# The modulation of a two-layer encoder, with w_mod as the stationary operand instead of the moving one

## The chip, the cores and the metric

The kernel runs on one core of one Trainium2 chip. The metric is the device time of one execution in microseconds (us). Three runs of the kernel before took 2306.74, 2308.64 and 2313.41 us; the median, 2308.64, is the time before.

## The reference, cut to what matters

Two sequences of 256 and 512 tokens, each with one conditioning vector `c`, go through two layers of width D = 1024. All is float32. Each layer begins with a modulation: six vectors of 1024 values per sequence, made from `c` by one matrix of 1024 x 6144, shift, scale and gate the layer's two halves.

```python
def trunk(x, c, w_mod, b_mod, ...):
    for i in range(DEPTH):                                  # DEPTH = 2
        mod = jax.nn.silu(c) @ w_mod[i] + b_mod[i]          # (1, 1024) @ (1024, 6144)
        sh1, sc1, g1, sh2, sc2, g2 = jnp.split(mod, 6, axis=-1)
        h = modulate(rmsnorm(x, norm1_g[i]), sh1, sc1)
        mix = even_mixer(h, ...) if i % 2 == 0 else odd_mixer(h, ...)
        x = x + g1[:, None, :] * mix
        h = modulate(rmsnorm(x, norm2_g[i]), sh2, sc2)
        x = x + g2[:, None, :] * swiglu(h, ffn_w_gu[i], ffn_w_down[i])
    return rmsnorm(x, final_g)
```

`even_mixer` (layer 0) holds a differential attention and a gated linear attention (GLA); `odd_mixer` (layer 1) holds an mLSTM. The change touches neither, but the modulation runs beside them.

## The kernel before, in words

The 768 tokens of both sequences are worked on together, features on the partitions. Weights come from memory in units of 1 MB, 1024 rows by 256 columns (`RAW`), into two buffers `raw[0]` and `raw[1]`. ScalarE copies a unit rounded to the faster float32r type (`w_hi`, line 1123), VectorE subtracts that from the unit (`w_lo`, line 1453), and TensorE multiplies both parts. SP issues all weight loads in one order; each waits until the buffer's unit before is split (`unit_split`). Every engine runs its own instruction list, and semaphores tie them; the order of work is written out by hand.

The modulation of both layers is 48 units of w_mod, `q` = 0 to 47; 8 give the first layer's first shift and scale (`moda`), the other 40 are spread. Of these 24 run one per iteration of the attention (`attention`, line 839 and on, on the TensorE side: scores of iteration it+2, one unit, transposes `turn_diff` at line 857, `values` at line 868), and 16 in the GLA stage, four in each of four combinations of direction and head pair (`gla`). An attention iteration has 256 keys (the first 8) or 512 (the other 16).

For a unit, `mod_rows` makes 8 products with `c` as the stationary operand (128x4, two conditioning vectors) and the unit as the moving one (256 columns), into one row tile of PSUM (line 669). Units for which `mod_plain` holds (even q, and the last 16) multiply plain float32, which the trace shows as two matmul records for each product; the others are split first, as weights are, and multiply float32r twice, by `c_split`. After each unit VectorE copies the row, 4x256, out of PSUM into `mod_row` (line 1478), and TensorE's next unit waits for that (`mod_taken`). After every four units TensorE turns the rows into columns with two products by the constant `pick` (`mod_turn`, line 642). `complete` (line 1483) adds the bias and makes the gains of the norms once in each of three stages.

The opening: SP loads c and then the first units; ScalarE's queue issues the loads of x (lines 1375, 1376). TensorE alternates a unit with the transposes of one feature tile of x (line 815). Then come the sums of squares (`norm_sums`: six products with a 128x128 plain float32 stationary and one moving column at lines 690 and 693), the broadcast of the reciprocal roots (line 702) and the first projection.

Of the kernel before, what the change touches and what calls it, by code (L numbers as in the profile page):

```python
# [22 lines left out]
P = 128  # L23
D = 1024
KD = D // P
DEPTH = 2
# [20 lines left out]
MOD_LATE = DEPTH * MOD_UNITS - 4 * 4  # L47
Y_PAIRS = (2, 3, 1, 0)
MOD_GROUP = 4
MOD_FIRST = 2 * D // UNIT  # L50


MODS_PER_COMBO = 4
assert MOD_FIRST == KD
MOD_STAGES = ((0, 0, MOD_FIRST), (0, MOD_FIRST, MOD_UNITS - MOD_FIRST), (1, 0, MOD_UNITS))
# [15 lines left out]
def mod_plain(q):  # L71


    return q % 2 == 0 or q >= MOD_LATE


def plan_units():
# [3 lines left out]
    def add(name, n, width, split=None):  # L81
        nonlocal u, s
        phases.append(Phase(name, u, n, s, width))
        u += n
        s += n if split is None else split

    add("moda", MOD_FIRST, RAW, sum(not mod_plain(q) for q in range(MOD_FIRST)))
    for l in range(DEPTH):
        if l % 2 == 0:
            add(f"aq{l}", 2, RAW)  # L90
            add(f"lowrank{l}", 1, KD * NARROW_E)
            for name, n in (("ak", 2), ("av", 2), ("bqk", 2), ("bvg", 4)):
                add(f"{name}{l}", n, RAW)

            add("modb", MOD_LATE - MOD_FIRST, RAW, sum(not mod_plain(q) for q in range(MOD_FIRST, MOD_LATE)))
# [12 lines left out]
def build(nc, w, outs):  # L108
# [6 lines left out]
    with ctx:  # L115
# [23 lines left out]
        w_lo = [own(f"w_lo{b}", [P, RAW], F32R) for b in range(2)]  # L139
# [23 lines left out]
        c_cols = own("c_cols", [P, KD, 4])  # L163
        c_split = own("c_split", [P, KD, 4], F32R)
        MR = 32 * (MOD_GROUP - 1) + 4
        pick = own("pick", [MR, MOD_GROUP, 2])
        F = region(ROW)
        mod_row = at("mod_row", F, [MR, 2, UNIT])
# [101 lines left out]
        late_mod_loaded = [sem(f"late_mod_loaded{b}") for b in range(4)]  # L270
# [3 lines left out]
        mod_taken = sem("mod_taken")  # L274
        mod_turned = sem("mod_turned")
# [5 lines left out]
        mod_zero = sem("mod_zero")  # L281
# [133 lines left out]
        def mod_phase(q):  # L415

            return by_name["moda"].u0 + q if q < MOD_FIRST else by_name["modb"].u0 + q - MOD_FIRST

# [12 lines left out]
        def mod_splits(q):  # L431

            ph = by_name["moda" if q < MOD_FIRST else "modb"]
            return ph.s0 + sum(not mod_plain(k) for k in range(0 if q < MOD_FIRST else MOD_FIRST, q + 1))
# [28 lines left out]
        def _(sp):  # L463
# [6 lines left out]
            def stream(name, parts):  # L470

                ph = by_name[name]
                for i, j in units(sp, ph.n):
                    b = (ph.u0 + j) % 2
                    sp.wait_ge(unit_split, ph.s0 + j - 1 + 2 * i)
# [28 lines left out]
            def load_mod(q, buffer, loaded):  # L504
                src = rows(w["w_mod"][q // MOD_UNITS])[:, :, q % MOD_UNITS * UNIT:(q % MOD_UNITS + 1) * UNIT]
                dst = buffer.rearrange("p (k c) -> p k c", k=KD)
                for k in (0, KD // 2):
                    sp.dma_start(dst[:, k:k + KD // 2, :], src[:, k:k + KD // 2, :]).then_inc(loaded, 16)

            def stream_mod(first, end):  # L510
                for q in range(first, end):
                    u = mod_phase(q)

                    if q >= 2:
                        before = q - 2 if q < MOD_FIRST or q >= MOD_FIRST + 2 else None
                        if before is None:
                            sp.wait_ge(unit_split, by_name["modb"].s0 + q - MOD_FIRST - 1)
                        elif mod_plain(before):
                            sp.wait_ge(mod_full, before + 1)
                        else:  # L520
                            sp.wait_ge(unit_split, mod_splits(before))
                    load_mod(q, raw[u % 2][:], raw_loaded[u % 2])

            stream_mod(0, MOD_FIRST)
            sp.wait_ge(mod_full, MOD_FIRST)
            for l in range(DEPTH):
                if l % 2 == 0:
# [7 lines left out]
                    stream_mod(MOD_FIRST, MOD_LATE)  # L535
                    sp.wait_ge(mod_full, MOD_LATE)
                    for k in range(MOD_ALL - MOD_LATE):
                        if k >= 4:
                            sp.wait_ge(mod_full, MOD_LATE + k - 3)
                        load_mod(MOD_LATE + k, late_buffer[k % 4], late_mod_loaded[k % 4])  # L540
                    sp.wait_ge(mod_full, MOD_ALL)
# [23 lines left out]
        def _(pool):  # L565
# [32 lines left out]
            nc.gpsimd.memset(pick[:], 0.0).then_inc(pool_made, 1)  # L598
            for k in range(2):
                pool.wait_ge(pool_made, 14 + k)  # L600
                nc.gpsimd.affine_select(out=pick[:], in_=pick[:], compare_op=ALU.not_equal, fill=1.0, base=-2 * k,
                                        pattern=[[-32, MOD_GROUP], [-1, 2]], channel_multiplier=1).then_inc(pool_made, 1)
# [29 lines left out]
        def _(pe):  # L632
# [3 lines left out]
            def mod_turn(group):  # L636

                if group == 0:
                    pe.wait_ge(pool_made, 16)
# [6 lines left out]
            def mod_rows(q):  # L646

                if q >= MOD_LATE:
                    k = q - MOD_LATE
                    pe.wait_ge(late_mod_loaded[k % 4], 32 * (k // 4 + 1))  # L650
                    passes = ((c_cols, late_buffer[k % 4]),)
                else:
                    u = mod_phase(q)
                    b = u % 2
                    if mod_plain(q):
                        pe.wait_ge(raw_loaded[b], 32 * (u // 2 + 1))
                        passes = ((c_cols, raw[b]),)
                    else:
                        pe.wait_ge(unit_split, mod_splits(q))
                        passes = ((c_split, w_hi[b]), (c_split, w_lo[b]))  # L660
                        if q == 1:
                            pe.wait_ge(c_ready, 3)
                if q in (MOD_FIRST, MOD_UNITS):
                    pe.wait_ge(mod_ready, 1 if q == MOD_FIRST else 2)
                if q:
                    pe.wait_ge(mod_taken, q)
# [1279 lines left out]
```

## Time and profile before

| | |
|---|---|
| median of three runs | 2308.64 us |
| span of the profiled execution | 2301.7 us |
| TensorE busy (matmul records) | 2141.4 us, 93% |
| VectorE, ScalarE busy | 811.4 us, 625.1 us |
| attention stage, from the third scores to the last values | 302.6 to 445.4 us |
| GLA stage up to the first state product | 445.4 to 535.5 us |

Everything below is from that one profiled execution. Engines are PE (TensorE's matmuls), PEld (TensorE's weight loads, which overlap matmuls), DVE (VectorE), ACT (ScalarE), POOL (GpSimd) and SP (the queue that issues weight loads). In the rows of single instructions the columns are: start in us, time in us, engine, line, operation, result<-operands, shape, and the number merged into the row; in square brackets the idle time before, and what ended it. A row that merges several lasts from the first one's start to the last one's end, and a matmul's end is modelled. The table by stretches gives, for each stretch, its length, then for every engine its busy time and instructions, then the granted clock of TensorE (PEclk; 1.00 is 2.4 GHz and 0.50 is 1.2 GHz), the share of DMA time and GB/s.

### The profile page before, as it was taken

Reading aid. Unit: us, or ns where it says so; the run is one execution under the profiler, and the core shown is the slowest. Engines: PE = TensorE matmul, PEld = TensorE weight load, DVE = VectorE, ACT = ScalarE, POOL = GpSimd, SP = SyncE. Lnnn points to the kernel's source line nnn. Section 1 sums busy time; section 2 is a strip of 40 time slices with the busy share of each in tenths; the row PEclk is TensorE's granted clock in tenths of the full one; section 3 lists DMA queues with packets and bytes.
Section 4 is the critical chain, followed back from the end, with each engine's and each line's share of the span. In section 5 each row is a group of like instructions: output and inputs, shape, how many; then the busy total and the mean of one; then the engine's idle time right before and its main releaser. Section 6 shows DMA issues by size and latency. Waiting matters only on the chain.

```text
span 2301.7 us, 30054 instructions
## 1 busy us (share of the span) xinstructions
PE 2141.4 (93%) x12497; PEld 1782.9 (77%) x12497; DVE 811.4 (35%) x1449; ACT 625.1 (27%) x1016; POOL 40.0 (2%) x71
## 2 busy tenths in 40 slices
PE   5899989888898999999999889987889999999998
PEld 2788955435687888888888779965678888888887
DVE  3411157644345222222223441158634222222232
ACT  3322235551123211111211332244314221112112
POOL 1000000100000000000000000020000000000000
PEclk8899999997598999999999999998899999999999
DMA  6221135652022121222112122100022212222111
GB/s 208 76 74 56 55 130 164 201 186 71 1 64 56 55 67 39 69 72 73 49 51 74 38 66 63 56 19 1 19 55 55 73 43 63 79 62 55 56 51 67
DMA packets 226625, 161.81 MB, mean 70 GB/s; under 512 B 7596, under 2 KB 224776, under 8 KB 226536
## 3 DMA queue, kind: packets, MB, share of 16 engines
q1 hardware_dynamic: 225088, 156.46, 22.4%
q10 hardware_dynamic: 952, 3.67, 0.4%
q8 instruction: 63, 1.03, 0.2%
q0 software_dynamic: 496, 0.43, 0.1%
q14 instruction: 26, 0.21, 0.0%
HBM read 157.40 MB, written 3.15 MB: 70 GB/s over the span
## 4 chain that ended last, share of the span: by engine, by line
PE 83%; DVE 7%; DMA 4%; ACT 3%; issue 2%; SPq 0%; ACTq 0%; POOL 0%; DVEq 0%
PE bank L718 56%; PE bank L707 11%; PE bank L730 4%; PE bank L669 4%; DMA raw<-in_w_mod_dram 3%; PE bank L1006 1%; PE bank L936 1%; PE bank L950 1%; ACT w_hi L1123 1%; DVE w_lo L1453 1%; PE bank L944 1%; PE bank L807 1%; PE bank L979 1%; DVE weights L1809 1%; PE bank L702 1%
## 5 line engine op out<-in xcount | busy, mean ns | idle before, releaser
L718 PE MATMUL bank<-h_hi,w_hi 128*128 128x256 f32 (+1 forms) x1792 | 458.8, 338 | 10.6 <-DVE lf_row L1749 4.7
L718 PE MATMUL bank<-h_hi,w_lo 128*128 128x256 f32 (+1 forms) x1792 | 459.0, 338 | 0.0
L718 PE MATMUL bank<-h_lo,w_hi 128*128 128x256 f32 (+1 forms) x1792 | 457.4, 337 | 0.0
L1453 DVE TENSOR_TENSOR w_lo<-raw,w_hi 128x2048 fp32r<-128x2048 f32 (+2 forms) x126 | 263.6, 2092 | 426.2 <-ACT w_hi L1123 425.6
L718 PEld LDWEIGHTS bank<-h_hi,w_hi 128*128 128x128 f32 x1792 | 337.6, 189 | 51.9 <-DVE lf_row L1749 5.0
L718 PEld LDWEIGHTS bank<-h_lo,w_hi 128*128 128x128 f32 x1792 | 338.1, 189 | 38.2
L718 PEld LDWEIGHTS bank<-h_hi,w_lo 128*128 128x128 f32 x1792 | 337.8, 188 | 38.4
L1123 ACT ACTIVATE w_hi<-raw 128x2048 fp32r<-128x2048 f32 (+2 forms) x126 | 219.9, 1745 | 237.8 <-PE bank L718 161.1
L1595 DVE TENSOR_TENSOR prod<-silu_g,bank 128x256 f32<-128x256 f32 x88 | 44.8, 551 | 452.9 <-PE bank L718 450.1
L707 PE MATMUL bank<-w_hi,h_hi 128*128 128x256 f32 x672 | 190.6, 284 | 3.0 <-ACT z_e L1134 2.2
L707 PE MATMUL bank<-w_lo,h_hi 128*128 128x256 f32 x672 | 190.2, 283 | 0.0
L707 PE MATMUL bank<-w_hi,h_lo 128*128 128x256 f32 x672 | 190.2, 283 | 0.0
L718 PE MATMUL bank<-act_hi,w_hi 128*128 128x256 f32 x704 | 179.4, 337 | 4.4 <-DVE prod L1595 4.4
L718 PE MATMUL bank<-act_lo,w_hi 128*128 128x256 f32 x704 | 181.1, 339 | 0.0
L718 PE MATMUL bank<-act_hi,w_lo 128*128 128x256 f32 x704 | 180.5, 338 | 0.0
L1578 DVE SCALAR_TENSOR_TENSOR x<-bank,mod,x 128x256 f32<-128x256 f32 (+1 forms) x96 | 54.7, 613 | 276.0 <-PE bank L718 275.4
L718 PEld LDWEIGHTS bank<-act_hi,w_hi 128*128 128x128 f32 x704 | 132.4, 188 | 21.0 <-DVE prod L1595 5.7
L718 PEld LDWEIGHTS bank<-act_hi,w_lo 128*128 128x128 f32 x704 | 132.6, 188 | 16.4
L718 PEld LDWEIGHTS bank<-act_lo,w_hi 128*128 128x128 f32 x704 | 132.3, 188 | 14.7
L1218 ACT ACTIVATE act_hi<-prod 128x768 f32 (+1 forms) x44 | 37.3, 847 | 363.6 <-DVE prod L1595 363.6
L707 PEld LDWEIGHTS bank<-w_hi,h_hi 128*128 128x128 f32 x672 | 129.0, 192 | 3.8 <-ACT z_e L1134 2.8
L707 PEld LDWEIGHTS bank<-w_hi,h_lo 128*128 128x128 f32 x672 | 129.0, 192 | 0.0
(242 smaller groups left out, 2165.9 us busy)
## 6 DMA issues: line engine op xcount, KB each, us to landing
raw<-in_ffn_w_gu_dram SPq DMA_DIRECT2D x88, 512.0 KB, 4.6
raw<-in_w_mod_dram SPq DMA_DIRECT2D x80, 512.0 KB, 4.7
raw<-in_even_w_in_dram SPq DMA_DIRECT2D x24, 512.0 KB, 4.6
raw<-in_ffn_w_down_dram SPq DMA_DIRECT2D x32, 384.0 KB, 3.8
raw<-in_odd_w_in_dram SPq DMA_DIRECT2D x24, 512.0 KB, 4.6
raw<-in_ffn_w_down_dram SPq DMA_DIRECT2D x32, 320.0 KB, 3.2
late<-in_w_mod_dram SPq DMA_DIRECT2D x16, 512.0 KB, 4.7
raw<-in_even_w_out_dram SPq DMA_DIRECT2D x8, 512.0 KB, 4.5
```

The source lines that it names most:

```text
L669: last = mm(bank[7][0:4, 0:UNIT], c[:, k, :], wt[:, k * UNIT:(k + 1) * UNIT], start=(k == 0 and n == 0), stop=(k == KD - 1 and n == len(pa ...
L702: mm(pair(2)[s][:, c:c + P], ones[:], rstd_diag[:, t, :], start=True, stop=True).then_inc(rstd_full, 1)
L707: last = mm(out, stationary[a], moving[b], start=(k == 0 and n == 0), stop=(k == K - 1 and n == 2))
L718: last = mm(pair(g)[s], wk[a], seq(operand[o][:, k, :], s), start=(k == 0 and n == 0), stop=(k == K - 1 and n == 2))
L730: last = mm(pair(m)[s], (w_hi, w_lo)[a][b][:, c:c + P], seq(operand[o][:, k, :], s), start=(k == 0 and n == 0), stop=(k == KD - 1 and n == 2))
L807: last = mm(pair(0)[s][0:width, :], wk[a], seq((h_hi, h_lo)[o][:, k, :], s), start=(k == 0 and n == 0), stop=(k == KD - 1 and n == 2))
L936: last = mm(bank[6 + it % 2][:, d * P:(d + 1) * P], k_e[c][rows, t * P:(t + 1) * P], q_e[c][rows, t * P:(t + 1) * P], start=True, stop=True)
L1123: fn(hi, r, ACT.Copy).then_inc(hi_ready, 1)
L1218: fn(act_hi[:, bass.ds(2 * i + j, 1), :].rearrange("p o t -> p (o t)"), prod[:], ACT.Copy).then_inc(act_hi_ready, 1)
L1453: v.tensor_tensor(lo, r, hi.bitcast(F32), ALU.subtract).then_inc(unit_split, 1)
L1578: last = v.scalar_tensor_tensor(seq(xf, s), pair(g)[s], gf, seq(xf, s), ALU.mult, ALU.add)
L1595: v.tensor_tensor(seq(prod, s), seq(silu_g, s), pair(2 * j + 1)[s], ALU.mult).then_inc(group_free, 1)
```

## The change

w_mod becomes the stationary operand, in plain float32 and without a split: 16 products of a 128x128 tile of a unit by the two columns of `c` give the modulation as columns, right where `complete` reads them in PSUM. With that `mod_row`, `pick`, the turns, `c_split`, the splits of w_mod and all copies of VectorE between units go away; nothing is waited for between units but the load.

The opening changes its order: SP issues the loads of x first, then eight loads of 1 MB, each 128 rows of w_mod by 2048 columns, into eight buffers of their own (among them the four of w_hi and w_lo, which nothing uses yet). TensorE waits for x, transposes three tiles, and then does one wide unit (16 products, one per column tile, accumulated over the eight loads) behind each further tile. The next weight load waits for the fourth of these units.

The 40 later units are loaded into a ring of six buffers: the two raw ones as before, and from the third unit on the w_hi and w_lo buffers too, once TensorE is through with the last projection. A buffer is loaded again when its unit is multiplied. VectorE calls `complete` three times, in the attention between two iterations.

```diff
--- before.py
+++ after.py
@@ -424,19 +407,21 @@
...
-        MOD_ALL = DEPTH * MOD_UNITS
-        MOD_TILES = UNIT // P
-        late_buffer = [raw[0][:], raw[1][:]] + [at(f"late{b}", W[b], [P, RAW])[:] for b in range(2)]
...
-        def mod_columns(group, m):
-
-            c = UNIT + (m * MOD_UNITS + group * MOD_GROUP % MOD_UNITS) * 2
-            return bank[7][:, c:c + 2 * MOD_GROUP]
+        modb = by_name["modb"]
+        wide = [raw[0][:], at("mod_hi0", W[0], [P, RAW])[:], at("mod_lo0", L[0], [P, RAW])[:],
+                raw[1][:], at("mod_hi1", W[1], [P, RAW])[:], at("mod_lo1", L[1], [P, RAW])[:],
+                at("mod_h0", H + 16384, [P, RAW])[:], at("mod_h1", H + 24576, [P, RAW])[:]]
+        RING = 6
+        ring = [raw[modb.u0 % 2][:], raw[(modb.u0 + 1) % 2][:], wide[1], wide[4], wide[2], wide[5]]
+
+        def mod_column(l, c):
+
+            return bank[7][:, (l * MODT + c) * 2:(l * MODT + c) * 2 + 2]
+
...
@@ -501,28 +487,25 @@
...
-
-            def stream_mod(first, end):
-                for q in range(first, end):
-                    u = mod_phase(q)
-
-                    if q >= 2:
-                        before = q - 2 if q < MOD_FIRST or q >= MOD_FIRST + 2 else None
-                        if before is None:
-                            sp.wait_ge(unit_split, by_name["modb"].s0 + q - MOD_FIRST - 1)
-                        elif mod_plain(before):
-                            sp.wait_ge(mod_full, before + 1)
-                        else:
-                            sp.wait_ge(unit_split, mod_splits(before))
-                    load_mod(q, raw[u % 2][:], raw_loaded[u % 2])
-
-            stream_mod(0, MOD_FIRST)
-            sp.wait_ge(mod_full, MOD_FIRST)
+            def stream_rest():
+                for n in range(MOD_REST):
+                    if n < 2:
+                        sp.wait_ge(unit_split, modb.s0 - 1 + n)
+                    elif n == 2:
+                        sp.wait_ge(group_full, groups_before["out0"])
+                    if n >= RING:
+                        sp.wait_ge(mod_full, MOD_FIRST + n - RING + 1)
+                    l, u = rest_of(n)
+                    src = rows(w["w_mod"][l])[:, :, u * UNIT:(u + 1) * UNIT]
+                    dst = ring[n % RING].rearrange("p (k c) -> p k c", k=KD)
+                    for k in (0, KD // 2):
+                        sp.dma_start(dst[:, k:k + KD // 2, :], src[:, k:k + KD // 2, :]).then_inc(mod_loaded[n % RING], 16)
+
+            sp.dma_start(x_rows[:, 0:2, :], w["x_prompt"][0].rearrange("(t p) d -> p t d", p=P)).then_inc(x_loaded, 16)
+            sp.dma_start(x_rows[:, 2:6, :], w["x_sample"][0].rearrange("(t p) d -> p t d", p=P)).then_inc(x_loaded, 16)
+            for k in range(KD):
+                sp.dma_start(wide[k], w["w_mod"][0, k * P:(k + 1) * P, 0:MOD_FIRST * UNIT]).then_inc(mod_loaded[k], 16)
+            sp.wait_ge(mod_full, 4)
...
@@ -633,55 +606,31 @@
...
-            def mod_turn(group):
...
-                pe.wait_ge(mod_taken, MOD_GROUP * (group + 1))
-                for m in range(MOD_TILES):
-                    last = mm(mod_columns(group, m), mod_row[:, group % 2, m * P:(m + 1) * P],
-                              pick[:].rearrange("r j s -> r (j s)"), start=True, stop=True)
-                last.then_inc(mod_turned, 1)
-
...
-                    if mod_plain(q):
-                        pe.wait_ge(raw_loaded[b], 32 * (u // 2 + 1))
-                        passes = ((c_cols, raw[b]),)
-                    else:
-                        pe.wait_ge(unit_split, mod_splits(q))
-                        passes = ((c_split, w_hi[b]), (c_split, w_lo[b]))
...
-                if q:
-                    pe.wait_ge(mod_taken, q)
-                for k in range(KD):
-                    for n, (c, wt) in enumerate(passes):
-                        last = mm(bank[7][0:4, 0:UNIT], c[:, k, :], wt[:, k * UNIT:(k + 1) * UNIT],
-                                  start=(k == 0 and n == 0), stop=(k == KD - 1 and n == len(passes) - 1))
+            def modulate_first(k):
+
+                pe.wait_ge(mod_loaded[k], 16)
+                for c in range(2 * KD):
+                    last = mm(mod_column(0, c), wide[k][:, c * P:(c + 1) * P], c_cols[:, k, :],
+                              start=(k == 0 and c == 0), stop=(k == KD - 1), skip_group_check=True)
                 last.then_inc(mod_full, 1)
 
             mods_done = [0]
 
-            def modulate_units(n):
-
-                for _ in range(n):
-                    q = mods_done[0]
-                    if q % MOD_GROUP == 0 and q not in (0, MOD_FIRST, MOD_UNITS):
-                        mod_turn(q // MOD_GROUP - 1)
-                    mod_rows(q)
-                    mods_done[0] = q + 1
-                    if q + 1 in (MOD_FIRST, MOD_UNITS, MOD_ALL):
-                        mod_turn(q // MOD_GROUP)
+            def modulate_units(count):
+
+                for _ in range(count):
+                    n = mods_done[0]
+                    l, u = rest_of(n)
+                    if u == 0:
+                        pe.wait_ge(mod_ready, 2)
+                    b = n % RING
+                    pe.wait_ge(mod_loaded[b], (16 if b < KD else 0) + 32 * (n // RING + 1))
+                    for m in range(MOD_TILES):
+                        for k in range(KD):
+                            last = mm(mod_column(l, u * MOD_TILES + m), ring[b][:, k * UNIT + m * P:k * UNIT + (m + 1) * P],
+                                      c_cols[:, k, :], start=(k == 0), stop=(k == KD - 1), skip_group_check=True)
+                    last.then_inc(mod_full, 1)
...
@@ -1023,10 +972,8 @@
...
+            pe.wait_ge(x_loaded, 32)
             for f in range(KD):
-                modulate_units(1)
-                if f == 0:
-                    pe.wait_ge(x_loaded, 32)
...
                 turn_tile(pair(f % 3), lambda t: x_rows[:, t, f * P:(f + 1) * P])
+                if f >= 3:
+                    modulate_first(f - 3)
+            for k in range(KD - 3, KD):
+                modulate_first(k)
...
@@ -1367,17 +1304,11 @@
...
-            act.wait_ge(mod_zero, 2)
-            fn(c_cols[:, :, 0:2].rearrange("p k s -> p s k"), bank[3][:, 0:16].rearrange("p (s k) -> p s k", s=2), ACT.Silu
+            fn(c_cols[:].rearrange("p k s -> p s k"), bank[3][:, 0:16].rearrange("p (s k) -> p s k", s=2), ACT.Silu
                ).then_inc(c_ready, 1)
-            act.wait_ge(c_ready, 1)
-            fn(c_split[:, :, 0:2], c_cols[:, :, 0:2], ACT.Copy).then_inc(c_ready, 1)
-            act.dma_start(x_rows[:, 0:2, :], w["x_prompt"][0].rearrange("(t p) d -> p t d", p=P)).then_inc(x_loaded, 16)
-            act.dma_start(x_rows[:, 2:6, :], w["x_sample"][0].rearrange("(t p) d -> p t d", p=P)).then_inc(x_loaded, 16)
...
@@ -1466,28 +1397,14 @@
...
-            def modulate_unit(q):
-
-                if q + 1 < MOD_LATE and q + 1 != MOD_FIRST and not mod_plain(q + 1):
-                    ph = by_name["moda" if q < MOD_FIRST else "modb"]
-                    split_at(ph, 0, mod_phase(q + 1) - ph.u0, mod_splits(q + 1))
-                group, r = q // MOD_GROUP, 32 * (q % MOD_GROUP)
...
-                    dve.wait_ge(mod_turned, group - 1)
-                v.tensor_copy(mod_row[r:r + 4, group % 2, :], bank[7][0:4, 0:UNIT]).then_inc(mod_taken, 1)
...
-            def complete(stage, l, c0, c1):
-
-                dve.wait_ge(mod_turned, (MOD_FIRST, MOD_UNITS, MOD_ALL)[stage] // MOD_GROUP)
-                columns = bank[7][:, UNIT:UNIT + 2 * MODT].rearrange("p (m u s) -> p m u s", m=MOD_TILES, s=2)
+            def complete(stage):
+
+                l, u0, u1 = MOD_STAGES[stage]
+                c0, c1 = u0 * MOD_TILES, u1 * MOD_TILES
+                dve.wait_ge(mod_full, (MOD_FIRST, MOD_UNITS, DEPTH * MOD_UNITS)[stage])
+                columns = bank[7][:, 2 * l * MODT:2 * (l + 1) * MODT].rearrange("p (c s) -> p c s", s=2)
                 for s in range(2):
-                    for k in range(MOD_TILES):
-                        m = v.tensor_tensor(mod[l][:, c0 + k:c1:MOD_TILES, s], columns[:, k, c0 // MOD_TILES:c1 // MOD_TILES, s],
-                                            b_cols[:, l * MODT + c0 + k:l * MODT + c1:MOD_TILES], ALU.add)
+                    m = v.tensor_tensor(mod[l][:, c0:c1, s], columns[:, c0:c1, s], b_cols[:, l * MODT + c0:l * MODT + c1], ALU.add)
...
@@ -1649,7 +1566,8 @@
...
                     differences(it)
-                    modulate_unit(MOD_FIRST + it)
+                    if it == MOD_UNITS - MOD_FIRST:
+                        complete(1)
...
@@ -1869,29 +1780,23 @@
...
-            v.memset(c_cols[:], 0.0).then_inc(mod_zero, 1)
-            v.memset(mod_row[:], 0.0).then_inc(mod_zero, 1)
-            dve.wait_ge(mod_zero, 2)
-
...
-            dve.wait_ge(c_ready, 2)
-            v.tensor_tensor(c_split[:, :, 2:4], c_cols[:, :, 0:2], c_split[:, :, 0:2].bitcast(F32), ALU.subtract).then_inc(c_ready, 1)
...
-                modulate_unit(q)
                 if 2 <= q < KD:
                     add_squares(0, q - 1)
+            complete(0)
             split_at(follows["moda"], 0, 0)
...
```

## Rows read from the trace of the kernel before

**Rows 1.** The page: busy time by engine, and the chain by engine.
```profile
PE 2141.4 (93%) x12497; PEld 1782.9 (77%) x12497; DVE 811.4 (35%) x1449; ACT 625.1 (27%) x1016; POOL 40.0 (2%) x71
PE 83%; DVE 7%; DMA 4%; ACT 3%; issue 2%; SPq 0%; ACTq 0%; POOL 0%; DVEq 0%
```
**Rows 2.** By stretches: the attention, the GLA stage, and the later GLA.
```profile
302.60:445.40 142.80, 125.80 (x733) 70.03 (x734) 101.94 (x254) 71.23 (x178) 0.00 (x0) 0.97 0.51 166
445.40:535.50 90.10, 72.59 (x318) 29.52 (x319) 46.81 (x91) 41.53 (x56) 10.37 (x12) 0.92 0.56 183
...
549.00:618.00 69.00, 67.86 (x296) 49.56 (x296) 24.33 (x98) 8.05 (x38) 0.00 (x0) 0.50 0.05 16
```
**Rows 3.** Timeline of the opening: the split of unit 1.
```profile
20.40 1.91 ACT L1123 ACTIVATE w_hi<-raw 128x2048 fp32r<-128x2048 f32 x1 [13.99 <-DMA raw<-in_w_mod_dram]
...
22.35 2.29 DVE L1453 TENSOR_TENSOR w_lo<-raw,w_hi 128x2048 fp32r<-128x2048 f32 x1 [15.54 <-ACT w_hi L1123]
```
**Rows 4.** Timeline of TensorE in the GLA stage: three plain units, the last among them.
```profile
503.65 3.61 PE L669 MATMUL bank<-raw,c_cols 128*4 128x256 f32 x16 [0.60 <-DVE mod_row L1478]
507.86 3.61 PE L669 MATMUL bank<-late,c_cols 128*4 128x256 f32 x16 [0.60 <-DVE mod_row L1478]
...
529.65 3.62 PE L669 MATMUL bank<-late,c_cols 128*4 128x256 f32 x16
```
**Rows 5.** By stretches: the opening, while loads are queued.
```profile
4.00:13.00 9.00, 6.00 (x16) 1.84 (x16) 0.79 (x7) 1.60 (x3) 7.66 (x23) 1.00 1.06 360
```
**Rows 6.** Timeline of weight loads, and stretches: the last sums of squares.
```profile
2287.25 1.42 PEld L693 LDWEIGHTS bank<-ones,square 128*128 128x128 f32 x12 [0.96 <-ACT square L1168]
...
2285.40:2288.70 3.30, 2.42 (x22) 2.34 (x22) 1.54 (x3) 0.84 (x1) 0.00 (x0) 1.00 0.00 0
2288.80:2290.00 1.20, 1.20 (x8) 1.20 (x7) 0.51 (x3) 0.21 (x1) 0.00 (x0) 0.50 0.00 0
```
**Rows 7.** Timeline of TensorE, and its stretch: the first sums of squares.
```profile
63.22 2.59 PEld L690 LDWEIGHTS bank<-ones,square_sum 128*128 128x128 f32 x12 [1.28 <-DVE square_sum L1505]
65.69 2.68 PEld L693 LDWEIGHTS bank<-ones,square 128*128 128x128 f32 x12
...
71.06 2.93 PE L702 MATMUL bank<-rstd_diag,ones 128*128 128x128 f32 x12 [2.60 <-DVE rstd_diag L1521]
...
63.30:68.40 5.10, 5.10 (x24) 5.07 (x24) 0.75 (x1) 3.33 (x3) 0.00 (x0) 0.50 0.99 325
```
**Rows 8.** The same behind layer 0's output projection, with two stretches.
```profile
702.21 1.39 PE L690 MATMUL bank<-ones,square_sum 128*128 128x1 f32 x12
704.48 2.26 PE L693 MATMUL bank<-ones,square 128*128 128x1 f32 x12 [0.88 <-ACT square L1168]
707.99 2.93 PE L702 MATMUL bank<-rstd_diag,ones 128*128 128x128 f32 x12 [1.25 <-DVE rstd_diag L1521]
...
702.20:705.00 2.80, 1.92 (x18) 1.82 (x16) 1.14 (x2) 0.84 (x1) 0.00 (x0) 1.00 0.00 0
705.00:706.70 1.70, 1.70 (x9) 1.66 (x8) 0.00 (x0) 0.00 (x0) 0.00 (x0) 0.50 0.00 0
```
**Rows 9.** Timeline of TensorE in the attention, and the stretch that follows.
```profile
394.24 1.77 PE L868 MATMUL bank<-z_v,diff_t 128*128 128x128 f32 x8
395.94 2.04 PE L847 MATMUL bank<-z_e 64*128 64x512 f32 x4
397.91 3.62 PE L669 MATMUL bank<-raw,c_cols 128*4 128x256 f32 x16
...
397.80:400.00 2.20, 2.20 (x12) 0.87 (x11) 2.20 (x2) 1.25 (x4) 0.00 (x0) 1.00 0.00 0
```
**Rows 10.** Timeline of the opening: the first transposed tile of x.
```profile
21.79 1.54 PE L815 MATMUL bank<-ident,x_rows 128*128 128x128 f32 x6 [8.67 <-DMA x_rows<-in_x_sample_dram]
```
**Rows 11.** VectorE's first logit bias (timeline), and the state products (groups by line).
```profile
456.86 1.14 DVE L1673 TENSOR_SCALAR gt<-bank,v_cols 128x256 f32<-128x256 f32 x2
...
L923 PE MATMUL bank<-z_v,kd_tok 64*64 64x128 f32 x160 | 6.6, 275 | 2.2 <-DVE states L1710 1.2 <-DVE gain L1495 1.1
```

More of the change, by code:

```diff
@@ L68, in __init__, with add @@
         self.name, self.u0, self.n, self.s0, self.width = name, u0, n, s0, width
[L71 to L74 removed]
 def plan_units():
     phases, u, s = [], 0, 0
[L81 removed]
+    def add(name, n, width):
         nonlocal u, s
@@ L84, in add @@
         u += n
-        s += n if split is None else split
-    add("moda", MOD_FIRST, RAW, sum(not mod_plain(q) for q in range(MOD_FIRST)))
+        s += n
+    add("moda", 0, RAW)
     for l in range(DEPTH):
@@ L93, in plan_units @@
                 add(f"{name}{l}", n, RAW)
-            add("modb", MOD_LATE - MOD_FIRST, RAW, sum(not mod_plain(q) for q in range(MOD_FIRST, MOD_LATE)))
+            add("modb", 0, RAW)
         else:
@@ L138, in build @@
         w_hi = [at(f"w_hi{b}", W[b], [P, RAW], F32R) for b in range(2)]
-        w_lo = [own(f"w_lo{b}", [P, RAW], F32R) for b in range(2)]
+        L = [region(RAW * 4) for b in range(2)]
+        w_lo = [at(f"w_lo{b}", L[b], [P, RAW], F32R) for b in range(2)]
         H = region(2 * KD * ROW)
@@ L162, in build @@
         v_cols = own("v_cols", [P, 44])
[L163 to L166, printed above, removed]
+        c_cols = own("c_cols", [P, KD, 2])
         F = region(ROW)
-        mod_row = at("mod_row", F, [MR, 2, UNIT])
         mod = [own(f"mod{l}", [P, MODT, 2]) for l in range(DEPTH)]
@@ L269, in build @@
         raw_loaded = [sem(f"raw_loaded{b}") for b in range(2)]
-        late_mod_loaded = [sem(f"late_mod_loaded{b}") for b in range(4)]
+        mod_loaded = [sem(f"mod_loaded{b}") for b in range(8)]
         hi_ready = sem("hi_ready")
@@ L425, in unit_parts, with rest_of @@
             return tuple(wt[b][:, 0:ph.width] for wt in (raw, w_hi, w_lo))
-        MOD_ALL = DEPTH * MOD_UNITS
-        MOD_TILES = UNIT // P
-        late_buffer = [raw[0][:], raw[1][:]] + [at(f"late{b}", W[b], [P, RAW])[:] for b in range(2)]
-        def mod_splits(q):
-            ph = by_name["moda" if q < MOD_FIRST else "modb"]
-            return ph.s0 + sum(not mod_plain(k) for k in range(0 if q < MOD_FIRST else MOD_FIRST, q + 1))
-        def mod_columns(group, m):
-            c = UNIT + (m * MOD_UNITS + group * MOD_GROUP % MOD_UNITS) * 2
-            return bank[7][:, c:c + 2 * MOD_GROUP]
+        modb = by_name["modb"]
[6 more added lines that the diff above has]
+            return bank[7][:, (l * MODT + c) * 2:(l * MODT + c) * 2 + 2]
+        def rest_of(n):
+            q = MOD_FIRST + n
+            return q // MOD_UNITS, q % MOD_UNITS
         def units(eng, n, peel=0):
@@ L474, in stream @@
                     b = (ph.u0 + j) % 2
-                    sp.wait_ge(unit_split, ph.s0 + j - 1 + 2 * i)
+                    if not (isinstance(i, int) and ph.s0 + j - 1 + 2 * i <= 0):
+                        sp.wait_ge(unit_split, ph.s0 + j - 1 + 2 * i)
                     for dst, src in parts(b, 2 * i + j):
@@ L534, in _ @@
                     stream_columns(f"bvg{l}", src, 2048)
[L535 to L541, printed above, removed]
+                    stream_rest()
+                    sp.wait_ge(mod_full, MOD_FIRST + MOD_REST)
                     stream_columns(f"out{l}", rows(w["even_w_out"][l // 2]), 0)
@@ L1884, in _ @@
             v.tensor_scalar(lam_s[0:1, 3:4], lam_s[0:1, 2:3], LAM_INIT, None, ALU.add).then_inc(lam_row, 1)
-            for q in range(MOD_FIRST):
+            for q in range(KD):
                 if q == 2:
```

70 lines of the change are left out of this document (8 added, 62 removed).

## The prediction

> **What bounds the kernel now.** I read the page's busy line first: TensorE is busy for 93% of the span, and by line the chain that ended last is mostly its matmuls [rows 1]. So what counts is how long TensorE needs for the modulation, and what it waits for in the three places where that runs: the opening, the attention stage and the gated-linear-attention (GLA) stage after it.
>
> By stage [rows 2] the attention stage lasts 142.8 us and the GLA stage 90.1 us, both at a granted clock near 1 (2.4 GHz). The chain of the opening [rows 3] alternates between the load of w_mod, ScalarE's copy (w_hi), VectorE's subtraction (w_lo) and TensorE: the split of every second unit lies on the path. Each unit ends in a row copy by VectorE for which the next unit waits [rows 4].
>
> The modulation has 48 units. A plain one is 16 matmul records of a 128x4 stationary and 256 moving columns, 3.61 us; consecutive units start 4.21 us apart [rows 4]: 0.6 us goes to the row copy. Loads that are queued back to back in the opening come at 360 GB/s [rows 5].
>
> **What the new form costs.** Now w_mod is stationary (128x128, plain float32) and c moves with 2 columns: 16 matmuls per unit. The nearest rows are the sums of squares, a 128x128 plain float32 stationary with 1 moving column. There 6 matmuls show as 12 pairs of a weight load and a matmul record, so a new unit is 32 pairs. At 2.4 GHz 12 weight loads take 1.42 us with the last one's tail, 0.113 us per pair [rows 6]; at 1.2 GHz the 24 weight loads of L690 and L693 run from 63.22 to 68.37, 0.214 us each [rows 7]. A unit is 3.6 us at 2.4 GHz and 6.85 us at 1.2 GHz. Bounds at 1.2 GHz: below, 0.206 (12 from 63.22 to the next line's first load at 65.69 [rows 7]); above, 0.244 with 128 moving columns (2.93 us for 12 [rows 8]). Two columns are nearest to one; I take 0.214.
>
> So the change is about even at 2.4 GHz and nearly doubles each unit at 1.2 GHz. **Which clock is granted decides.** The 24 pairs of [rows 7] stand back to back. In 63.3 to 68.4 weight loads fill 5.07 of 5.10 us, and the clock is 0.50 throughout (1.2 GHz). [Rows 8] show the fall: at 702.2 the same pairs follow on dense matmuls, and from 705.0 the clock is 0.50 with pairs still running (1.66 of 1.70 us). At 2288.8 [rows 6] it falls likewise, behind 2.34 of 3.30 us of weight loads. So a stream of weight loads with one moving column neither keeps the clock nor raises it. Today's units have 256 moving columns: at 397.8, behind 3.4 us of values and scores back to back, the clock returned and a plain unit ran in 3.62 us [rows 9].
>
> The Trainium skill, "TensorE: Matmul & The Clock Gate", Part 1, says that the gate follows how busy TensorE is. Taken at its word, gapless weight loads would keep 2.4 GHz, which is rival C below; in 63.3 to 68.4 this trace disagrees (0.50 with weight loads in 99% of the stretch).
>
> **Opening.** x moves ahead of w_mod in SP's queue: 3.15 MB at 0.36 MB/us from about 3 us land near 12 (now TensorE gets x at 21.8 [rows 10]). The eight wide 1 MB loads follow, the last near 34. TensorE behind the x wait: 8 transposed tiles of 1.3 us (1.54 with tail, [rows 10]), the small lam and bias work 0.9, and 8 units of 6.85: 12 + 10.4 + 0.9 + 54.8 = 78.1. Nothing there raises the clock, and loads are hidden. Then 5.2 for the sums [rows 7] and 1.25 to the broadcast of the norm, L702 (706.74 to 707.99, [rows 8]): it starts at 84.6 instead of 71.06 [rows 7]. **+13.5.** Gone from here are 4 splits, 8 row copies and 2 turns; aq0's first load, now released after four units, and its split (1.92 + 2.29 us [rows 3]) finish beside the sums.
>
> **Attention.** 24 units in 24 iterations. Loads no longer matter: the ring holds six units. SP waits for the last projection matmul before units 2 to 5, and behind that wait only their loads are queued; about 3 us each, needed from two units later on; uncovered they would cost 3 once. Per iteration of 512 keys, at 1.2 GHz: values 1.75, scores 2.0 [rows 9], transposes 0.85 (four of the opening's six, [rows 10]), 4.6 in all; with 256 keys half, 2.3. All at 1.2 GHz: 24 x 6.85 + 16 x 4.6 + 8 x 2.3 = 256.4, plus 1 for the one wait for VectorE before layer 1's units: 257 against 142.8, +114. Some comes back. In the 512-key iterations transposes, values and scores stand 4.6 us back to back, as before 397.8 where the clock returned; the next unit then loses it after some 2.8 us, as at 702.2 to 705.0. So each of 16 iterations does 2.8 us at double speed and saves as much: -45. The 256-key ones have only 2.3 us of such work beside 6.85, and I give them nothing. **+70**, between -10 (all at 2.4 GHz: 24 x 3.6 + 16 x 2.3 + 8 x 1.15 = 132) and +114.
>
> VectorE loses 12 splits of 2.3 us and all copies there, ScalarE 12 copies of 1.9: off the path once TensorE is slower, so worth 0.
>
> **GLA.** 16 units, here contiguous but for 6 transposes and the logits per combination, so no work that returns the clock. TensorE reaches its second unit only after VectorE's chain to the first logit bias, 12.7 us behind the attention (445.4 to 458.1, [rows 11]); one unit hides there. Then logits 2.6, two units 13.7, transposes 1.3, one unit 6.85; the second combination 27.4 + 2.6 + 1.3, the others 28.7 each: the last unit ends near 571 instead of 533.3 [rows 4]. **+38**, from -10 at 2.4 GHz to +44 with dearer logits. The turn and its two copies go: **-1**. The state products behind (160 records, busy 6.6 us at full clock, [rows 11]) start at 1.2 GHz and are half hidden under VectorE's updates: **+3**, from 0 to 6.6. From 548 the clock is 0.50 already, to 618 [rows 2]: no further loss there, and the rest of the kernel is untouched. POOL loses three small instructions and VectorE two memsets, worth 0.
>
> **Sum.** 13.5 + 70 + 38 - 1 + 3 = 123.5 on the profiled 2301.7: 2425. The median of the runs is 6.9 above the profile: **2432 us**. A measurement of this kernel tells about 0.3% from no change.
>
> **Rivals.**
> A. *The clock hardly returns in the attention.* The lost 45 come on top, and a few us of dearer logits and states: 2482. For it: 549 to 618 is gapless TensorE work (67.9 of 69 us) at 0.50 all along [rows 2]. Against it: 394.4 to 397.8.
> B. *The 512-key iterations keep 2.4 GHz throughout*, since 2.3 of their 5.9 us are then dense: 16 x 5.9 + 8 x 9.15 = 168 instead of 213; the time falls to 2387. Against it: at 705.0 the clock fell 2.8 us after the dense work, and a unit takes 3.6.
> C. *Weight loads count, and the clock stays at 2.4 GHz: faster.* The opening is then 12 + 8 x 0.8 + 0.9 + 8 x 3.6 = 48, L702 near 52.5: -18. Attention -10, GLA -10, turn -1: -39, **2270**. Its place is the first wide units: it decides if a stretch of two-column pairs raises the granted clock from 0.50. Against it stand the three stretches above; for it, that they are short (24 pairs) and have one column, not two.
> D. *The change does not do what it says* (loads pace the units anyhow, so that gains and losses cancel): near 2309. Little for it: 1 MB takes about 3 us at the opening's rate, less than any unit.
>
> **How the numbers follow.** Forecast 0.56, A 0.18, B 0.10, C 0.13, D 0.03. The forecast's own range, with the pair at 0.206 to 0.225 and a third of the 45 either way, is 2405 to 2460. The range takes in A and B with a small margin for the price of the pair: **2380 to 2497**; C and D stay outside, 0.16. Slower by over 0.3%: 0.84; faster: 0.13; within: 0.03.
>
> **What would show it.** In the profile after: the granted clock in the opening, attention and GLA (forecast 0.50 in the opening and GLA, 0.5 to 0.8 in the attention); 32 weight loads per unit at 0.21 us there; L702's broadcast, whatever its new line, at about 85 us; waits of TensorE for w_mod loads near 0; the attention stage near 213 us, from unit ends to GLA's last unit near 126. A granted clock near 1 in the attention, or units of 3.6 us there, would make the prediction wrong at its root; a unit far from 6.85 us at 0.50 would make the price wrong.

## The result, and the profile after

The changed kernel takes 2437.38 us (median of four executions, 2432.82 to 2439.09) against 2307.72 us of the kernel before on the same chip: 1.057 times as long, 95% interval 1.054 to 1.060. The forecast was 2432 with a range of 2380 to 2497. The profiled execution has a span of 2435.2 us, 133.5 more than before.

The page of the changed kernel, its busy line, the granted clock in 40 slices, and the chain by engine; they answer to [rows 1].

```profile
PE 2318.1 (95%) x13217; PEld 2045.0 (84%) x13217; DVE 756.0 (31%) x1376; ACT 595.6 (24%) x999; POOL 39.5 (2%) x68
...
PEclk6799955665556999999999989999899999999999
...
PE 91%; DVE 5%; ACT 2%; issue 1%; DMA 0%; SPq 0%; POOL 0%; ACTq 0%; DVEq 0%
```

VectorE and ScalarE lost 55 and 30 us of work, and the span grew all the same: TensorE has 177 us more, and the chain is now its own for 91% (83% before). The clock line shows where: at 60.9 us a slice, the sixth to the thirteenth, some 300 to 790 us, are at half clock or little above. That is the attention, the GLA stage and the later GLA work, the last of which had 0.50 before too [rows 2].

The same by stretches (length, then busy time and instructions of PE, PEld, DVE, ACT and POOL, granted clock, share of DMA time, GB/s): the units of the opening, the attention, and the GLA stage up to the last unit. The latter two answer to [rows 2], where they had a clock of 0.97 and 0.92.

```profile
22.60:75.30 52.70, 52.70 (x251) 52.70 (x250) 3.07 (x4) 6.86 (x12) 0.00 (x0) 0.50 0.34 129
312.60:542.40 229.80, 227.94 (x1095) 197.69 (x1096) 66.14 (x215) 49.58 (x166) 0.00 (x0) 0.58 0.38 125
542.40:668.00 125.60, 120.11 (x555) 115.13 (x553) 39.38 (x66) 41.34 (x56) 10.37 (x12) 0.52 0.26 85
```

In the first row weight loads fill all 52.70 of 52.70 us and the clock is 0.50, 1.2 GHz. In all three TensorE is busy for 96 to 100% of the time; only its clock is gone.

Single instructions of TensorE in the changed kernel (timeline; L613 and L630 are units of w_mod, L764 transposes of x, L651 the broadcast of the first norm, L679 the first projection, L796 scores, L806 `turn_diff`, L817 values, L859 transposes in the GLA stage, L872 state products, L893 the first product behind them). They answer to [rows 4], [rows 7] and [rows 9].

```profile
19.11 3.72 PE L613 MATMUL bank<-c_cols,raw 128*128 128x2 f32 x32
22.69 1.52 PE L764 MATMUL bank<-ident,x_rows 128*128 128x128 f32 x6
24.01 6.83 PE L613 MATMUL bank<-c_cols,mod_hi 128*128 128x2 f32 x32
...
81.75 2.93 PE L651 MATMUL bank<-rstd_diag,ones 128*128 128x128 f32 x12 [1.32 <-DVE rstd_diag L1438]
88.34 0.98 PE L679 MATMUL bank<-h_hi,w_hi 128*128 128x256 f32 x2 [3.66 <-DVE h_lo L1450]
...
395.74 6.99 PE L630 MATMUL bank<-c_cols,mod_hi 128*128 128x2 f32 x32
402.59 1.09 PE L806 MATMUL bank<-ident,diff 128*128 128x128 f32 x4
403.48 1.91 PE L817 MATMUL bank<-z_v,diff_t 128*128 128x128 f32 x8
405.32 2.08 PE L796 MATMUL bank<-z_e 64*128 64x512 f32 x4
407.33 6.99 PE L630 MATMUL bank<-c_cols,mod_lo 128*128 128x2 f32 x32
...
437.04 2.08 PE L796 MATMUL bank<-z_e 64*128 64x512 f32 x4
439.05 3.95 PE L630 MATMUL bank<-c_cols,raw 128*128 128x2 f32 x32
442.86 1.09 PE L806 MATMUL bank<-ident,diff 128*128 128x128 f32 x4
...
661.71 6.83 PE L630 MATMUL bank<-c_cols,mod_hi 128*128 128x2 f32 x32
669.48 11.82 PE L872 MATMUL bank<-z_v,kd_tok 64*64 64x128 f32 x160 [0.94 <-DVE gain L1412]
...
686.03 0.80 PE L893 MATMUL bank<-z_v,att_sum 128*128 128x128 f32 x2 [2.21 <-DVE att_sum L1647]
```

A unit is 32 records and ends with a modelled tail: 6.69 us from the start of the one at 24.01 to the next instruction at 30.70, 6.85 in the attention (395.74 to 402.59). At 439.05 the clock had come back, and the unit takes 3.81 to the start of its successor.

The spans split at five marks: the start of the first projection, of the third scores, of the first logits, the end of GLA's last unit, and the first product by `att_sum`. The kernels of the experiments stand beside, named by the number of moving columns; their changes follow. In the fifth and sixth the opening is loaded by columns, with 128 and with 2 columns moving there and 128 in the later units.

| us | before | after | 128 later | 32 later | 128 all | 128 later, 2 in the opening | 64 later | 128 in attention |
|---|---|---|---|---|---|---|---|---|
| opening, to the first projection | 77.7 | 88.3 | 88.0 | 91.5 | 63.3 | 91.8 | 88.5 | 91.3 |
| to the attention | 225.0 | 224.3 | 224.4 | 224.7 | 224.7 | 223.0 | 224.3 | 224.2 |
| attention | 142.6 | 230.1 | 139.6 | 224.0 | 139.6 | 139.6 | 154.5 | 139.6 |
| GLA, to its last unit | 88.0 | 125.8 | 77.4 | 125.9 | 77.5 | 77.4 | 126.1 | 125.8 |
| state products | 16.3 | 17.5 | 15.1 | 17.5 | 15.0 | 15.1 | 17.5 | 17.5 |
| the rest | 1752.1 | 1749.2 | 1751.5 | 1755.9 | 1745.4 | 1755.4 | 1752.6 | 1754.7 |
| span | 2301.7 | 2435.2 | 2296.0 | 2439.4 | 2265.6 | 2302.3 | 2363.4 | 2353.1 |

After against before: +10.7, -0.7, +87.5, +37.8, +1.2, -2.9, in sum the 133.5. The rest of the kernel, which no version touches, differs by up to 10.5 us between executions.

### The profile page after: what moved, and what is told of

Same layout as the page of the kernel before. It is cut to its first block, busy times and chain, and to the rows that moved or that the text cites. A ratio compares the mean times of both kernels' runs of the same rounds, so it can differ in the third digit from the quotient of the medians.

```text
span 2435.2 us, 31287 instructions
## 1 busy us (share of the span) xinstructions
PE 2318.1 (95%) x13217; PEld 2045.0 (84%) x13217; DVE 756.0 (31%) x1376; ACT 595.6 (24%) x999; POOL 39.5 (2%) x68
## 4 chain that ended last, share of the span: by engine, by line
PE 91%; DVE 5%; ACT 2%; issue 1%; DMA 0%; SPq 0%; POOL 0%; ACTq 0%; DVEq 0%
PE bank L667 53%; PE bank L656 10%; PE bank L630 10%; PE bank L679 4%; PE bank L613 2%; PE bank L796 1%; PE bank L817 1%; PE bank L955 1%; PE bank L885 1%; PE bank L899 1%; PE bank L764 1%; PE bank L806 1%; PE bank L893 1%; PE bank L756 1%; DVE weights L1720 1%
## 5 line engine op out<-in xcount | busy, mean ns | idle before, releaser
L1384 DVE TENSOR_TENSOR w_lo<-raw,w_hi 128x2048 fp32r<-128x2048 f32 (+2 forms) x110 | 227.0, 2063 | 371.8 <-ACT w_hi L1074 371.3
L1074 ACT ACTIVATE w_hi<-raw 128x2048 fp32r<-128x2048 f32 (+2 forms) x110 | 189.4, 1722 | 195.9 <-PE bank L667 159.3
L656 PEld LDWEIGHTS bank<-w_lo,h_hi 128*128 128x128 f32 x672 | 129.2, 192 | 0.0
```

The costliest lines, as they stand in the source:

```text
L656: last = mm(out, stationary[a], moving[b], start=(k == 0 and n == 0), stop=(k == K - 1 and n == 2))
L1074: fn(hi, r, ACT.Copy).then_inc(hi_ready, 1)
L1384: v.tensor_tensor(lo, r, hi.bitcast(F32), ALU.subtract).then_inc(unit_split, 1)
```

## The experiments

The theory: the loads of w_mod as such cost no more than the old units; what costs is that TensorE, with two columns moving behind each load, loses its full clock. The rivals: the plain float32 loads are slow by themselves, whatever moves; or something else in the change (the order of the loads, the wide units of the opening) does it. Moving more columns tells them apart, since it adds matmul work, removes none and leaves each load as it is.

**128 columns in the 40 later units.** The two columns of `c` are repeated 64 times; the first two of the result are the ones that are read.

```diff
-                            last = mm(mod_column(l, u * MOD_TILES + m), ring[b][:, k * UNIT + m * P:k * UNIT + (m + 1) * P],
-                                      c_cols[:, k, :], start=(k == 0), stop=(k == KD - 1), skip_group_check=True)
+                            c0 = (l * MODT + u * MOD_TILES + m) * 2
+                            last = mm(bank[7][:, c0:c0 + WIDE].rearrange("p (j s) -> p j s", s=2),
+                                      ring[b][:, k * UNIT + m * P:k * UNIT + (m + 1) * P],
+                                      c_cols[:, k:k + 1, :].to_broadcast([P, WIDE // 2, 2]),
+                                      start=(k == 0), stop=(k == KD - 1), skip_group_check=True)
```

> The changed kernel, but in the 40 later units each product moves 128 columns (c's two, repeated 64 times) instead of 2; the two that count come first, and the next column tile overwrites the rest. Weight loads, transfers and waits stay as they are, and TensorE's matmul work per unit grows 64 times. Clock theory (two moving columns let TensorE's clock fall, the weight loads cost 0.21 us only because of that): the granted clock is near 1 in the attention and GLA stages, a unit takes 3.6 to 3.9 us instead of 6.9, the attention stage about 140 to 150 us instead of 230, GLA to its last unit about 80 instead of 126, and the whole about 2300 us. Rival (32 loads of a 128x128 stationary per unit are what costs, whatever moves): no faster than 2437, and rather slower, since each record moves 128 columns under or behind its load: 2437 to 2480.

Measured: 2297.73 us (median of ten), 0.997 of the kernel before, 0.995 to 0.999. With 64 times as many moving columns in these units the changed kernel becomes 140 us shorter, as the clock theory expected (attention 139.6 us, GLA 77.4). By stretches, the attention and the end of the GLA stage:

```profile
312.40:452.00 139.60, 137.70 (x1097) 120.65 (x1097) 65.03 (x215) 49.52 (x166) 0.00 (x0) 1.00 0.62 202
467.70:471.30 3.60, 3.60 (x17) 3.60 (x18) 1.28 (x2) 3.51 (x4) 1.71 (x3) 0.50 0.00 0
471.60:529.40 57.80, 56.21 (x492) 54.91 (x490) 27.42 (x29) 28.56 (x39) 0.00 (x0) 1.00 0.51 164
```

The weight loads of one unit in this kernel, and of one in the changed kernel:

```profile
313.01 3.65 PEld L632 LDWEIGHTS bank<-c_cols,raw 128*128 128x128 f32 x32 [0.33 <-issue]
```
```profile
23.80 6.95 PEld L613 LDWEIGHTS bank<-c_cols,mod_hi 128*128 128x128 f32 x32
```

The same 32 loads take 3.65 us here and 6.95 there: with the clock at 1.00 a pair is 0.114 us with 128 columns moving behind it. With two columns at 2.4 GHz it is 0.112 (the unit at 19.11 above: 3.58 us from its start to the next instruction). So the loads are not slow by themselves, and the extra columns are hidden behind them. After the wait at the first logits of the GLA stage, where the clock has gone, it is back within the first unit (0.50 up to 471.3, 1.00 from 471.6): these units raise the clock, they don't only keep it.

**32 columns in the 40 later units**: the same edit with `WIDE = 32`.

> As the run with 128 moving columns, with 32 (c's two, 16 times) in the 40 later units. Clock theory: more moving work than with 2, but still most of a unit's time is weight loads alone; I expect the clock to come back in more attention iterations than the 10 of the changed kernel, and GLA to stay at 1.2 GHz: attention 190 to 225 us, the whole 2390 to 2435. Rival (the loads' price alone): as the changed kernel, attention 230, the whole 2437.

Measured: 2441.19 us in a single execution, as with two columns and above the 2390 to 2435 expected. A unit in the GLA stage of this kernel, and its attention by stretch, which takes in the first 4.8 us of the GLA stage:

```profile
555.77 7.04 PE L632 MATMUL bank<-c_cols,raw 128*128 128x32 f32 x32
```
```profile
316.20:545.00 228.80, 227.84 (x1123) 197.25 (x1123) 68.94 (x229) 53.88 (x174) 0.00 (x0) 0.60 0.39 126
```

Sixteen times the columns change the clock (0.60 here, 0.59 over the attention alone, against 0.58) and the time next to not at all: the attention is 6.1 us shorter, the opening 3.1 longer, whose first unit ran at the slow clock here. The clock was expected back in more units than the ten of the changed kernel; it came in eleven of the 24, in one of them hardly (6.49 us). So it isn't more columns as such that helped with 128: the effect doesn't grow in proportion.

**64 columns in the 40 later units**: the same edit with `WIDE = 64`.

> The changed kernel, with 64 moving columns in the 40 later units (c's two columns 32 times), between 32, which brought nothing (2441 us), and 128, which brought all of the loss of attention and GLA back (2298 us). The weight loads are the same. If the moving columns decide as a step, the time is one of these two: about 2440 (attention 230 us, units of 6.9 us) or about 2298 (attention 138 us, units of 3.8 us). If they decide by how much else is dense around a unit, the 512-key iterations of the attention keep 2.4 GHz and the GLA stage doesn't: attention some 150 to 190 us, GLA 126 us, 2350 to 2400 in all. I take the last for the likeliest. If the columns don't matter and something else in the run with 128 did it, 2440.

Measured: 2371.35 us, 1.030 of before (1.026 to 1.035). The likeliest of the three expectations in time and in GLA; its reason was only half right. The attention's first three units, its stretch from 344.5, and the GLA stage of this kernel:

```profile
313.40:340.70 27.30, 27.30 (x124) 24.66 (x122) 6.79 (x29) 5.43 (x22) 0.00 (x0) 0.50 0.64 205
344.50:414.60 70.10, 70.10 (x557) 60.29 (x556) 33.77 (x108) 26.06 (x88) 0.00 (x0) 1.00 0.56 182
489.90:593.30 103.40, 103.40 (x477) 101.45 (x476) 25.35 (x28) 26.86 (x36) 0.00 (x0) 0.50 0.28 92
```

The same unit runs at 2.4 GHz among scores, transposes and values, and at 1.2 GHz in the GLA stage, where little else stands between units. But 344.5 is still among the iterations of 256 keys: they hold the clock as well as those of 512. Three units at the start of the attention had to pass before it came.

**128 columns in the attention alone**: as the first, but `n_cols = WIDE if n < 24 else 2`, so that the 16 units of the GLA stage move two columns.

> The changed kernel, with 128 moving columns in the 24 units of the attention alone; the 16 of the GLA stage keep two columns. If each stage pays for its own clock, the attention falls from 230 to 138 us and the GLA stage stays at 126 us up to its last unit, perhaps 1 to 3 us less since its first unit starts at the full clock: 2437 - 92 = 2345, between 2340 and 2350. If the GLA stage's loss were the attention's clock carried over (it starts cold in the changed kernel), it would fall to 84 us too, and the time would be the 2298 of the run with 128 columns in all 40 units.

Measured: 2350.4 us, 1.019 of before (1.015 to 1.024). By stretches, attention and GLA stage:

```profile
315.50:455.10 139.60, 137.69 (x1097) 120.64 (x1097) 65.04 (x215) 49.53 (x166) 0.00 (x0) 1.00 0.63 202
462.20:580.90 118.70, 113.05 (x512) 109.55 (x512) 33.89 (x45) 34.93 (x45) 10.30 (x12) 0.50 0.27 89
```

The attention is at 139.6 us as with 128 in all 40 units, the GLA stage at 125.8 as in the changed kernel. Each stage pays for its own units: an attention at full clock hands nothing on. (The expectation is wrong in saying that the GLA stage starts cold in the changed kernel: its first unit takes 4.52 us there, from 545.48, and hides behind VectorE's chain.) The time lies 5 us above the 2345 expected, just outside 2340 to 2350; in the profiled execution the opening came out 3.0 us longer than in the changed kernel and the untouched rest 5.5.

**The opening by columns, with 128 or with two moving.** Both keep the 128 columns of the later units. The eight loads of the opening become units of 1024 x 256 that are finished one by one, as later:

```diff
-                sp.dma_start(wide[k], w["w_mod"][0, k * P:(k + 1) * P, 0:MOD_FIRST * UNIT]).then_inc(mod_loaded[k], 16)
+                sp.dma_start(wide[k].rearrange("p (k c) -> p k c", k=KD), rows(w["w_mod"][0])[:, :, k * UNIT:(k + 1) * UNIT]
+                             ).then_inc(mod_loaded[k], 16)
...
-                for c in range(2 * KD):
-                    last = mm(mod_column(0, c), wide[k][:, c * P:(c + 1) * P], c_cols[:, k, :],
-                              start=(k == 0 and c == 0), stop=(k == KD - 1), skip_group_check=True)
+                for m in range(MOD_TILES):
+                    for i in range(KD):
+                        c0 = (k * MOD_TILES + m) * 2
+                        last = mm(bank[7][:, c0:c0 + FIRST].rearrange("p (j s) -> p j s", s=2),
+                                  wide[k][:, i * UNIT + m * P:i * UNIT + (m + 1) * P],
+                                  c_cols[:, i:i + 1, :].to_broadcast([P, FIRST // 2, 2]),
+                                  start=(i == 0), stop=(i == KD - 1), skip_group_check=True)
```

With `FIRST = 128`:

> As the run with 128 moving columns, and the opening too: its eight loads of 1 MB are column units (1024 rows by 256 columns, as the later ones), each finished by itself with 128 moving columns, instead of 128 rows by 2048 columns accumulated over all eight. Clock theory: the opening keeps 2.4 GHz once it is reached, a unit there takes 3.7 us instead of 6.62, the broadcast of the first norm starts at 57 to 62 us instead of 81.75, and the whole is about 2280 us, below the kernel before. Rival (price of the loads): the broadcast near 82 or later.

With `FIRST = 2`:

> As the run before this one (column units in the opening, 128 moving columns in the 40 later units), but with 2 moving columns in the opening. It parts the order of the loads from the moving columns. Clock theory: the opening is as in the changed kernel, units of 6.6 us, the broadcast of the first norm at 79 to 83 us, the whole some 22 us above the run with 128 everywhere, about 2300. Rival (the order of the first loads is what the opening costs): the broadcast comes as early as in the run with 128 everywhere.

Measured: 2277.23 us with 128 (0.989 of before, 0.985 to 0.993) and, in a single execution, 2304.01 with two. A unit and its successor, the broadcast of the norm and the first projection with 128, and the units as a stretch:

```profile
24.14 3.74 PE L618 MATMUL bank<-c_cols,mod_hi 128*128 128x128 f32 x32
27.71 0.82 PE L774 MATMUL bank<-ident,x_rows 128*128 128x128 f32 x6
...
56.73 2.93 PE L661 MATMUL bank<-rstd_diag,ones 128*128 128x128 f32 x12 [2.88 <-DVE rstd_diag L1448]
63.32 0.98 PE L689 MATMUL bank<-h_hi,w_hi 128*128 128x256 f32 x2 [3.66 <-DVE h_lo L1460]
...
24.20:51.00 26.80, 26.80 (x242) 26.80 (x242) 2.87 (x3) 6.86 (x12) 0.00 (x0) 1.00 0.81 256
```

With two columns, in the same order of loads:

```profile
19.31 6.98 PE L618 MATMUL bank<-c_cols,raw 128*128 128x2 f32 x32 [0.35 <-DMA raw<-in_w_mod_dram]
26.16 1.52 PE L774 MATMUL bank<-ident,x_rows 128*128 128x128 f32 x6
27.47 6.83 PE L618 MATMUL bank<-c_cols,mod_hi 128*128 128x2 f32 x32
34.16 1.52 PE L774 MATMUL bank<-ident,x_rows 128*128 128x128 f32 x6
...
85.21 2.93 PE L661 MATMUL bank<-rstd_diag,ones 128*128 128x128 f32 x12 [1.31 <-DVE rstd_diag L1448]
91.79 0.98 PE L689 MATMUL bank<-h_hi,w_hi 128*128 128x256 f32 x2 [3.66 <-DVE h_lo L1460]
```

The order of the loads is not the cause, the moving columns are: a unit takes 3.57 us to its successor with 128 columns and 6.69 with two, and 28.5 us lie between the two first projections. With 128 the broadcast came at 56.73, just ahead of the 57 to 62 expected; with two it came at 85.21, later than the 79 to 83 expected, since here the first unit too was slow (6.85 us).

In these two openings the clock is read from the durations. The clock column reads 1.00 with two columns as well (from 27.50 to 78.60, where a unit takes 6.69 us): in that execution it shows no other value until shortly before the first projection, so its 1.00 for the stretch with 128 columns proves nothing by itself.

The version with 128 columns everywhere is faster than both kernels of this study, by 1.1% and 6.6%: it is rid of the splits, row copies and turns, as the change meant, and doesn't pay with the clock. Against before it gains 14.3 us in the opening, 3.0 in the attention, 10.5 in the GLA stage and 1.3 at the states; the other 6.7 of the profile stand in the untouched rest and are no gain.

## Why the prediction was right, step by step

The sum was made on the profile, 123.5 against 133.5 measured. That the forecast of 2432 came within 6 us of 2437.38 is in part luck: the attention was 17.5 us too low, and 2.8 too much for the opening, 3.6 by which stages that were given nothing came out shorter, and 4.7 from the step between span and median (6.9 added, 2.2 measured) made up for most of it.

**The price of a unit** was right at both clocks: 6.85 us forecast, 6.69 to 6.85 measured at 1.2 GHz, 3.6 against 3.57 to 3.68 at 2.4. One moving column (the sums of squares) was a fair stand-in for two, and even 128 cost the same at 2.4 GHz.

**Which clock is granted** was the step on which all hung, and the table settles it: in every version a stage follows its own moving columns. Rival C needed that a stretch of loads with two columns raises the clock; in 52.70 us without a gap it didn't. Its price was fair: it forecast -39 at full clock, and with 128 columns everywhere the marks show -29; the attention gave 3 in place of 10 (139.6 us, 132 forecast). The Trainium skill, "TensorE: Matmul & The Clock Gate", Part 1, ties the gate to how busy TensorE is. If weight loads count as busy, this trace disagrees: PEld was busy for 52.70 of 52.70 us at 0.50.

**Opening**: +13.5 forecast for the broadcast, which would start at 84.6. It started at 81.75, +10.7. The step that failed is "nothing there raises the clock": the first unit ran at 2.4 GHz (3.58 us from 19.11 to 22.69), behind 24 transposes. In three of the other kernels' executions that unit takes 6.7 to 6.9, and the first projection then starts at 91.3 to 91.8, 13.6 to 14.1 later than before: the forecast, without that return.

**Attention**: +70 forecast, +87.5 measured, the largest miss. The all-cold sum of 257 us fits, but the clock gave back less than the 45. Ten of the 24 units ran at 2.4 GHz in whole or in part; by the start of the next instruction they take 42.4 us in place of 68.5, and with scores that were faster just ahead of them I count 29 us. 257 - 29 = 228, measured 230.1. The mechanism was right: the clock returns behind transposes, values and scores of 512 keys, as at 437.04 to 439.05. The shape was wrong: not every iteration of 512 keys gets 2.8 us, but eight of the 16 get all of their unit or a part of it (3.80 to 5.86 us in place of 6.85), and the others none (395.74, 407.33). Two of the 256-key iterations, which were given nothing, got it too, behind the first scores of 512 keys (units at 370.52 and 377.67). Rival A would have had none of it (+114); rival B's attention was 168 us.

**GLA**: +38 forecast, +37.8 measured; one unit hides behind VectorE's chain, the others stand at 6.7 to 6.85 one behind the other, and the last ends 125.8 us behind the attention (126 forecast). **Turn and states**: -1 + 3 forecast, +1.2 measured; the 160 state products run at half clock (11.82 us). What hides them is VectorE's update, as supposed.

**What was costed at nothing**: TensorE's waits at the units, over the whole span, in the table of waits:

```profile
PE bank L630 <- DVE gain L1412: 1.3, 1, 1.3
```

That is the one wait for VectorE, for which the sum had 1 us; none for a load of w_mod stands in that table. Nothing is left for rival D.

What stays open is why the clock returns in one 512-key iteration and not in the next, whose work is the same; no run here varied that.

## What to carry to other kernels

When an operand becomes the stationary one, price the weight loads at the clock that they leave behind them, and look in the trace for a stretch of the same shape with its granted clock: TensorE can be 100% busy at half speed. Here repeating the two moving columns to 128, in an opening loaded by columns and in all later units, cost nothing that shows and turned a loss of 5.7% into a gain of 1.1%. Test such a remedy at more than one width, and stage by stage, for 32 brought nothing and 64 helped one stage alone.

## What the runs showed of the hardware

At 2.4 GHz 64 times the moving columns are free behind a plain float32 weight load of 128x128: a unit of 32 loads takes 3.57 us to its successor with 128 columns (24.14 to 27.71) and 3.58 with two (19.11 to 22.69). And with them the clock came and stayed: the granted clock of the attention went from 0.58 to 1.00, and a unit of the opening from 6.69 to 3.57 us.

The clock column can mislead at the start of an execution. It read 1.00 over an opening whose units took 6.69 us each (two columns, loaded by columns), so there the duration of a known instruction tells more.

The same instructions can meet another clock in the next execution. In the first kernel with 128 later columns, whose opening is that of the changed kernel, the three tiles of transposes ahead of the first unit and that unit read:

```profile
14.95 3.39 PE L768 MATMUL bank<-ident,x_rows 128*128 128x128 f32 x18
18.17 4.31 PE L614 MATMUL bank<-c_cols,raw 128*128 128x2 f32 x32
```

18 transposes take 4.03 to 4.05 us in the other executions, at 1.2 GHz; here the last of them were faster already. Ahead of them, behind a wait of 9.5 us, stand only six more transposes and four small products, 2.4 us in all, so the clock rose on transposes. The Trainium skill, "TensorE: Matmul & The Clock Gate", Part 4, says that transposes don't bring the full clock; these rows (3.39 against 4.03) speak against it for the float32 ones of this kernel. The unit behind them took 4.31 us, part of it at either clock.
